# Decoder layer with 32 experts: first weight unit split sooner, expert outputs summed in PSUM, last down piece ordered by output halves

## What was changed

The first unit of the first block is split by ScalarE before it copies the transposed input, and the load of `mem` is issued after the second weight block instead of before it. Four PSUM banks are started with the residual by identity matmuls (some of the warm-up matmuls around the routing go), and all experts' put-back matmuls accumulate there: VectorE's additions to `h_s` go, and the final norm reads PSUM. The last down piece is multiplied by output halves; VectorE copies each half on its own, and the put-back matmuls of a half wait for that half alone. Other temporary results move to other banks.

```diff
--- before.py
+++ after.py
@@ -118,8 +118,8 @@
 P_UNIT = UNITS.index(("P", "cols", 0))
 O_UNIT = UNITS.index(("O0", "rows", 0))
 assert FRONT.index("PPM") == FRONT.index("PA") + 1 and FRONT.index("PA") % RING_SLOTS < RING_SLOTS - 1
-XE_BANK, PUT_BANK, ACT_BANK, DOWN_BANK, XET_BANK = 2, 3, 4, 5, 6
-BACK_BANKS = (4, 7, 3, 6)
+XE_BANK, PUT_BANK, ACT_BANK, DOWN_BANK, XET_BANK = 2, 5, 0, 5, 1
+SUM_BANKS = (3, 4, 6, 7)
 UNIT_SLOTS = 3
 UNIT_W = 1024
 
@@ -420,8 +420,8 @@
         act_turned = sem("act_turned")
         actT_ready = sem("actT_ready")
         y_ready = sem("y_ready")
+        left_done = sem("left_done")
         put_done = sem("put_done")
-        added = sem("added")
         stored = sem("stored")
 
         block = ctx.enter_context(nc.Block())
@@ -502,6 +502,7 @@
                     sp.dma_start(dst, ap).then_inc(got_block[n % RING_SLOTS], 16)
                 if name == "A":
                     sp.dma_start(rope[:], rope_c.rearrange("(b p) c -> p b c", p=P)).then_inc(got_rope, 16)
+                if name == "IQ":
                     sp.dma_start(mem_s[:], mem.rearrange("a (b p) d -> p (a b) d", p=P)).then_inc(got_mem, 16)
                 if name == "K":
                     consts = [(iota[:], iota_c), (before_f[:], before_c), (causal[:], causal_c), (fold[:], expert_c),
@@ -636,6 +637,7 @@
                 return bank(name)
 
 
+            split(0)
             act.wait_ge(dve_emptied, EMPTIED["gains"])
             for j in range(4):
                 t = empty(("xT", j))
@@ -643,10 +645,9 @@
                     k = 2 * j + c
                     ins = nc.scalar.activation(xT_hi[:, k, :], t[:, c * S:(c + 1) * S], ACT.Copy, scale=gT[:, k:k + 1])
                 ins.then_inc(xT_hi_ready, 1)
-                if j == 1:
-                    split(0)
-            for u in range(1, 4):
-                split(u)
+                if j == 1 or j == 2:
+                    split(j)
+            split(3)
             split(4)
             act.wait_ge(got_mem, 16)
             squares_of(mem_s, 8, 0)
@@ -829,14 +830,14 @@
                         nc.scalar.activation(actT, psum[:, ACT_BANK, :].rearrange("p (q c) -> p q c", c=P), ACT.Copy)\
                           .then_inc(actT_ready, 1)
                         copy_xeT(i + 1)
-                        act.wait_ge(piece_used, PIECES * (i + 1))
-                        nc.scalar.activation(y_s, psum[:, DOWN_BANK, :], ACT.Copy).then_inc(y_ready, 1)
 
 
             nc.scalar.activation(warm[:], eps_s[:], ACT.Sqrt)
             for b in range(B):
-                act.wait_ge(added, 4 * NE * rounds + 2 * (b + 1))
-                squares_of(h_s, 24, b).then_inc(last_squares, 1)
+                act.wait_ge(put_done, 3 + b)
+                both = psum[:, SUM_BANKS[2 * b]:SUM_BANKS[2 * b] + 2, :].rearrange("p a n -> p (a n)")
+                nc.scalar.activation(view(gate_area, 0, D), both, ACT.Square,
+                                     accum_out=st[:, 24 + b:25 + b]).then_inc(last_squares, 1)
                 act.wait_ge(last_squares, b + 1)
                 nc.scalar.activation(st[:, 28 + b:29 + b], st[:, 24 + b:25 + b], ACT.Sqrt, bias=eps_s[:, 0:1],
                                      scale=1.0 / D).then_inc(squares, 1)
@@ -1150,19 +1151,9 @@
             link(nc.vector.reduce_sum(rsm[:, 7:8], rt8[:, 1, 0:MAX_ROUNDS], AX.X))
             nc.vector.tensor_copy(rounds_i[:, :], rsm[0:1, 7:8]).then_inc(route_done, 1)
 
-            def take_back(n):
-
-                for j in range(4):
-                    b, hf = j // 2, j % 2
-                    cols = slice(hf * 512, hf * 512 + 512)
-                    dve.wait_ge(put_done, 4 * n + j + 1)
-                    nc.vector.tensor_tensor(h_s[:, b, cols], psum[:, BACK_BANKS[j], :], h_s[:, b, cols],
-                                            ALU.add).then_inc(added, 1)
-
-
             nc.vector.memset(putT, 0.0).then_inc(putT_ready, 1)
             dve.wait_ge(xe_turned, 1)
-            nc.vector.memset(y_s, 0.0).then_inc(y_ready, 1)
+            nc.vector.memset(y_s, 0.0).then_inc(y_ready, 2)
             dve.wait_ge(route_done, 1)
             rounds = rounds_of(dve)
             link_base = own[0]
@@ -1173,8 +1164,6 @@
                         i = r * NE + e
 
                         gather_columns(e + 1, i + 1)
-
-                        take_back(i)
 
                         for b in range(B):
                             nc.vector.tensor_scalar(put[:, b, :], iota[:], posm[:, b, bass.ds(e, 1)],
@@ -1193,19 +1182,22 @@
                         dve.wait_ge(lin_ready, 2 * i + 2)
                         nc.vector.tensor_tensor(act_s, lin, sig, ALU.mult).then_inc(act_ready, 1)
 
+                        dve.wait_ge(left_done, i + 1)
+                        nc.vector.tensor_copy(y_s[0:SLOTS, :], psum[0:SLOTS, DOWN_BANK, :]).then_inc(y_ready, 1)
+                        dve.wait_ge(piece_used, PIECES * (i + 1))
+                        nc.vector.tensor_copy(y_s[SLOTS:P, :], psum[SLOTS:P, DOWN_BANK, :]).then_inc(y_ready, 1)
+
                 nc.vector.tensor_scalar(posm[:], posm[:], -float(SLOTS), None, ALU.add).then_inc(dve_own, 1)
                 dve.wait_ge(dve_own, link_base + r + 1)
-            take_back(NE * rounds)
-
             for b in range(B):
                 dve.wait_ge(squares, 4 + b)
                 nc.vector.reciprocal(st[:, 30 + b:31 + b], st[:, 28 + b:29 + b]).then_inc(inverse, 1)
                 dve.wait_ge(inverse, 4 + b)
-                dve.wait_ge(added, 4 * NE * rounds + 2 * (b + 1))
+                dve.wait_ge(put_done, 3 + b)
                 dve.wait_ge(got_late, 32)
                 for hf in range(2):
                     cols = slice(hf * 512, hf * 512 + 512)
-                    nc.vector.scalar_tensor_tensor(out=fin[:, b, cols], in0=h_s[:, b, cols],
+                    nc.vector.scalar_tensor_tensor(out=fin[:, b, cols], in0=psum[:, SUM_BANKS[2 * b + hf], :],
                                                    scalar=st[:, 30 + b:31 + b], in1=gf_bc[:, cols], op0=ALU.mult,
                                                    op1=ALU.mult).then_inc(g_final, 1)
 
@@ -1505,8 +1497,20 @@
                 ins = nc.tensor.matmul(t[:, b * NE:(b + 1) * NE], parts_T[:, b, :], fold[:], start=True, stop=True)
             done(ins)
 
+            def bank_free(n):
+
+                last = [name for name, _ in JOBS if BANK[name] == n][-1]
+                pe.wait_ge(emptied[OWNER[last]], EMPTIED[last])
+
+            def begin_sum(b, hf):
+                bank_free(SUM_BANKS[2 * b + hf])
+                pe.wait_ge(dve_emptied, EMPTIED["out", b, hf])
+                nc.tensor.matmul(psum[:, SUM_BANKS[2 * b + hf], :], ident[:], h_s[:, b, hf * 512:hf * 512 + 512],
+                                 start=True, stop=False)
+
+            begin_sum(0, 0)
+            begin_sum(0, 1)
             t = fill("pos")
-            keep_busy(t_total, 7)
             pe.wait_ge(selected, 1)
             nc.tensor.matmul(t[:, 0:NE], before[:], sel[:, 0, :], start=True, stop=True)
             nc.tensor.matmul(t[:, NE:2 * NE], ones_b[:], sel[:, 0, :], start=True, stop=False)
@@ -1531,34 +1535,30 @@
                     ins = nc.tensor.transpose(psum[:, XET_BANK, q * P:(q + 1) * P], xe_s[:, q * P:(q + 1) * P], ident[:])
                 ins.then_inc(xe_turned, 1)
 
-            def put_back(n):
-
-
-                pe.wait_ge(y_ready, n + 1)
+            def put_back(n, last=False):
+
+
                 pe.wait_ge(putT_ready, n + 1)
-                for j in range(4):
+                for j in (0, 2, 1, 3):
                     b, hf = j // 2, j % 2
+                    if b == 0:
+                        pe.wait_ge(y_ready, 2 * n + 1 + hf)
                     part = slice(hf * SLOTS, (hf + 1) * SLOTS)
-                    nc.tensor.matmul(psum[:, BACK_BANKS[j], :], putT[part, b, :], y_s[part, :],
-                                     start=True, stop=True).then_inc(put_done, 1)
-
-            def bank_free(n):
-
-                last = [name for name, _ in JOBS if BANK[name] == n][-1]
-                pe.wait_ge(emptied[OWNER[last]], EMPTIED[last])
+                    ins = nc.tensor.matmul(psum[:, SUM_BANKS[j], :], putT[part, b, :], y_s[part, :], start=False, stop=last)
+                    if last:
+                        ins.then_inc(put_done, 1)
 
             bank_free(XE_BANK)
+            begin_sum(1, 0)
+            gather(0)
+            begin_sum(1, 1)
             bank_free(XET_BANK)
-            keep_busy(psum[:, XET_BANK, :], 3)
-            gather(0)
-            keep_busy(psum[:, XET_BANK, :], 3)
             turn_gathered(0)
+            keep_busy(psum[:, XE_BANK, :], 3)
             pe.wait_ge(dve_emptied, EMPTIED["total"])
             pe.wait_ge(act_emptied, EMPTIED["x2T", 1, 1])
             pe.wait_ge(parts_ready, 1)
             pe.wait_ge(got_parts, 24 * 16)
-            bank_free(PUT_BANK)
-            keep_busy(psum[:, PUT_BANK, :], 3)
```

(36 more changed lines are left out.)

## The program it belongs to

```python
xn = rmsnorm(h, norm_mix_g)
proj = xn @ w_in                         # queries, keys, values, indexer, pool input, memory queries
y_attn, y_pool, y_mem = ...              # sparse attention, causal pooling, attention into memory tokens
gates = sigmoid(xn @ w_gate + b_gate)    # three gates of 1024 channels
h = h + (gates[0]*(y_attn@w_proj_attn) + gates[1]*(y_pool@w_proj_pool) + gates[2]*(y_mem@w_proj_mem)) @ w_out
xt = rmsnorm(h, norm_ffn_g)
# top 4 of 32 experts for each token, gate = softmax of the four router logits
for e in range(32):                      # rows = the tokens that chose e
    hb  = xt[rows] @ w_up[e] + b_up[e]   # 1024 -> 2048
    glu = minimum(hb[:, :1024], 7);  lin = clip(hb[:, 1024:], -7, 7)
    act = glu * sigmoid(1.702*glu) * (lin + 1)
    h[rows] += gate * (act @ w_down[e] + b_down[e])
out = rmsnorm(h, norm_final_g)
```

## Baseline

| | |
|---|---|
| time, median of 3 runs | 1157.09 us (1156.27 to 1157.46) |
| profiled execution: its own time, span | 1156.16 us, 1154.4 us |
| TensorE busy | 1099.1 us (95%) |
| VectorE, ScalarE, GpSimd busy | 355.2, 234.6, 146.6 us |
| moved by DMA | 443.83 MB, mean 384 GB/s |
| chain that ended last | TensorE 65%, DMA 27%, VectorE 5%, ScalarE 2% |
| VectorE additions to `h_s` (L1159) | 132, 81.9 us in all |

### Its profile

The page is one execution under the profiler, slowest core; times in us unless marked ns, Lnnn a source line. Parts: engine busy times, 40 slices in busy tenths (PEclk is TensorE's granted clock), DMA queues, the critical chain, the costliest instruction groups (busy, mean ns, idle before and its releaser), DMA issues.

```text
span 1154.4 us, 14325 instructions
## 1 busy us (share of the span) xinstructions
PE 1099.1 (95%) x5720; PEld 507.8 (44%) x5720; DVE 355.2 (31%) x762; ACT 234.6 (20%) x429; POOL 146.6 (13%) x67
## 2 busy tenths in 40 slices
PE   8999999999999999999999999999999999999996
PEld 7889999843333333333333333333333333333332
DVE  4587575442222222222222222222222222222222
ACT  5454554421111111111111110111111111111112
POOL 5862667600000000000000000000000000000000
PEclk9999999999999999999999999999999999999999
DMA  9664447999999999999999999999999999999994
GB/s 354 240 215 146 167 147 310 364 414 415 426 427 428 429 428 427 427 428 427 429 428 427 429 428 429 430 428 429 427 428 430 429 428 429 428 429 429 429 427 192
DMA packets 50258, 443.83 MB, mean 384 GB/s; under 512 B 6138, under 2 KB 9644, under 8 KB 25644
## 3 DMA queue, kind: packets, MB, share of 16 engines
q1 hardware_dynamic: 48448, 442.17, 91.9%
q10 hardware_dynamic: 1772, 1.14, 0.3%
HBM read 441.66 MB, written 1.05 MB: 384 GB/s over the span
## 4 chain that ended last, share of the span: by engine, by line
PE 65%; DMA 27%; DVE 5%; ACT 2%; issue 1%; POOL 0%; SPq 0%; DVEq 0%; ACTq 0%
PE psum L1584 25%; PE psum L1265 15%; PE psum L1620 14%; DMA ring<-in_w_up 11%; DMA my_area<-in_w_up 9%; DMA xv_area<-in_w_up 6%; PE psum L1542 4%; DVE gate_area L1194 1%; DVE gate_area L1190 1%; DVE gate_area L1188 1%; PE psum L1607 1%; ACT gate_area L829 1%; PE psum L1593 1%; PE psum L1340 1%; PE psum L1362 1%
## 5 line engine op out<-in xcount | busy, mean ns | idle before, releaser
L1584 PE MATMUL psum<-ring,gate_area 128*64 128x512 f32 x1344 | 304.7, 595 | 15.0 <-DMA ring<-in_w_up 14.9
L1159 DVE TENSOR_TENSOR h_s<-psum,h_s 128x512 f32<-128x512 f32 x132 | 81.9, 683 | 411.2 <-PE psum L1542 411.2
L1584 PEld LDWEIGHTS psum<-ring,gate_area 128*64 128x64 f32 x1344 | 93.3, 137 | 213.0 <-issue 170.1
L590 POOL TENSOR_TENSOR unit_lo<-ring,unit_hi 128x1024 fp32r<-128x1024 f32 (+1 forms) x62 | 146.2, 2366 | 77.2 <-ACT unit_hi L623 77.1
L1620 PE MATMUL psum<-ring,gate_area 128*64 128x512 f32 x624 | 141.6, 594 | 4.6 <-ACT gate_area L829 4.6
L823 ACT ACTIVATE gate_area<-gate_area 128x512 f32<-128x512 f32 x32 | 20.1, 630 | 518.0 <-DVE gate_area L1186 518.0
L1186 DVE TENSOR_SCALAR gate_area<-psum 128x512 f32<-128x512 f32 x32 | 22.1, 692 | 276.2 <-PE psum L1593 276.2
L1620 PEld LDWEIGHTS psum<-ring,gate_area 128*64 128x64 f32 x624 | 44.2, 137 | 84.6 <-issue 79.6
L1584 PE MATMUL psum<-xv_area,gate_area 128*64 128x512 f32 x320 | 73.6, 595 | 6.9 <-DMA xv_area<-in_w_up 6.9
L623 ACT ACTIVATE unit_hi<-ring 128x1024 fp32r<-128x1024 f32 (+1 forms) x62 | 64.0, 1037 | 50.0 <-PE psum L1265 49.0
L1542 PE MATMUL psum<-pT_s,gate_area 64*128 64x512 f32 x264 | 65.6, 615 | 0.7 <-ACT pT_s L833 0.7
(11 more groups left out here) (241 smaller groups left out, 1128.5 us busy)
## 6 DMA issues: line engine op xcount, KB each, us to landing
ring<-in_w_up SPq DMA_DIRECT2D x84, 2048.0 KB, 28.7
ring<-in_w_down SPq DMA_DIRECT2D x39, 2048.0 KB, 34.6
xv_area<-in_w_up SPq DMA_DIRECT2D x20, 2048.0 KB, 30.4
my_area<-in_w_up SPq DMA_DIRECT2D x16, 2048.0 KB, 30.8
pl_area<-in_w_down SPq DMA_DIRECT2D x14, 2048.0 KB, 27.3
my_area<-in_w_down SPq DMA_DIRECT2D x7, 2048.0 KB, 30.2
ring<-in_w_gate SPq DMA_DIRECT2D x6, 2048.0 KB, 8.0
ring<-in_w_in SPq DMA_DIRECT2D x4, 2048.0 KB, 16.4
```

The costliest lines, as they stand in the source:

```text
L590: nc.gpsimd.tensor_tensor(lo, src, hi.bitcast(F32), ALU.subtract).then_inc(lo_ready, 1)
L1159: nc.vector.tensor_tensor(h_s[:, b, cols], psum[:, BACK_BANKS[j], :], h_s[:, b, cols], ALU.add).then_inc(added, 1)
L1584: ins = nc.tensor.matmul(psum[lo:lo + SLOTS, c, :], lhsT, w[:, at:at + 512], start=(k == 0), stop=False)
```

## A guess before measuring

The prediction took the weight stream, with DMA engines fully busy, to bound the expert loop, so only the two ends could move the time: 1157.1 - 1.3 (end) - 0.5 (start) = 1155.3 us, range 1153.7 to 1157.0.

## Timing with the edit

Slower: a run takes 1.8% more time than it did.

The changed kernel takes 1176.6 us (median of 4 runs, 1176.45 to 1176.66), the kernel before 1156.68 us on the same chip: ratio 1.0175, 95% interval 1.0162 to 1.0187. It is slower by 20 us, where 1155.3 us was forecast. The traced execution has a span of 1174.8 us, 20.4 us more than before.

A forecast was written before the change was run, and what follows sets the result against it.

The forecast's parts named there:

- a gain of 1.3 us at the end: After the last down piece: left half copied while the right is multiplied, squares of the final norm 1.2 to 1.3 us sooner.
- 0.5 us at the start: TensorE's first projection: splitting unit one before the input copies lets it begin sooner, counted 0.5 us, between 0 and 1.
- nothing counted for the expert loop: Expert loop: weight stream sets the pace, so dropping VectorE's 132 additions or starting a put-back sooner gains nothing.
- the slower case that was named: Start and routing: late first block delays ScalarE's input copies, thinner warm-up lowers TensorE's clock; 1160 us, chance of slower 0.05.

## Afterwards

### Why the prediction was wrong

The forecast was 1155.3 us, a gain of 1.3 us at the end and 0.5 us at the start, with nothing counted for the expert loop. The kernel took 1176.6 us against 1156.7 before.

**The main cause: the last down piece is multiplied by output halves, and so TensorE's two halves no longer work side by side all the time.** A matmul of this stage has only 64 output slots, and writes to one half of the partitions (the left or the right half below); the trace has two records for each. In the kernel before, neighbours write to different halves, and TensorE runs them at the same time. The weight loads of the changed kernel show it (timeline: start us, duration us; x counts the loads). In the first down piece (`pl_area`), halves in turn, two loads begin in each 0.43 us; in the last piece (`ring`), by halves, one begins, five times, and then two or three:

```profile
667.18 0.15 PEld L1618 LDWEIGHTS psum<-pl_area,gate_area 128*64 128x64 f32 x2 [0.28 <-issue]
667.61 0.15 PEld L1618 LDWEIGHTS psum<-pl_area,gate_area 128*64 128x64 f32 x2 [0.28 <-issue]
668.03 0.14 PEld L1618 LDWEIGHTS psum<-ring,gate_area 128*64 128x64 f32 x1 [0.28 <-issue]
668.46 0.14 PEld L1618 LDWEIGHTS psum<-ring,gate_area 128*64 128x64 f32 x1 [0.29 <-issue]
668.89 0.14 PEld L1618 LDWEIGHTS psum<-ring,gate_area 128*64 128x64 f32 x1 [0.29 <-issue]
669.32 0.14 PEld L1618 LDWEIGHTS psum<-ring,gate_area 128*64 128x64 f32 x1 [0.29 <-issue]
669.75 0.14 PEld L1618 LDWEIGHTS psum<-ring,gate_area 128*64 128x64 f32 x1 [0.29 <-issue]
670.18 0.19 PEld L1618 LDWEIGHTS psum<-ring,gate_area 128*64 128x64 f32 x3 [0.29 <-issue]
670.61 0.19 PEld L1618 LDWEIGHTS psum<-ring,gate_area 128*64 128x64 f32 x2 [0.23 <-issue]
```

A record takes its 0.43 us whether a partner runs beside it or not, so a lone one wastes half of the engine. A load stands one record ahead of its matmul: by the starts of the matmul records four of the left half (668.46 to 669.75 us) run alone, and the first of the right half starts beside the fifth, at 670.18. From there on the right half stays four records behind, into the next expert's first up piece, whose last four records (675.38 to 676.67) run alone in their turn. So the two pieces take 20 steps of 0.43 us instead of 16, and four steps are 1.72 us. The measured growth is 1.75 us for an expert: 27.2 us became 28.95. The Trainium skill, page "TensorEngine Tiling (Array Packing)", section "Key Properties", says that different tiles can execute weight loads and matmuls in parallel; the trace agrees, with sixteen records in 3.60 us in turn and in 5.37 us by halves, at the end of the program where no next expert overlaps.

Three runs pin it down. With the halves in turn again and the rest of the change kept, the kernel took 1153.9 us. With the order by halves alone in the kernel before, it took 1179.6 us. With the halves in turn but other chunks of the activation (the blocks of it that are loaded as weights) beside each other it was 1154.0 us, so it is the halves and not a shared weight chunk.

**The step that failed: "frees engines that the loop doesn't wait for, so I count nothing for the loop".** The forecast took the weight stream to set the pace of the loop, and so put the loop's term at nothing. It looked at what the change takes away from the loop (VectorE's additions) and not at what it does to TensorE, the engine that is next in line. The reordering of one piece's matmuls was taken as free, with the piece's length unchanged; it costs 1.75 us on TensorE in every expert, and the loop grew by 21.2 us.

**The slack was read from the wrong place.** The DMA engines were fully busy from 300 us on, and TensorE's busy share was falling, so the loop was called bound by the weights. But the table has TensorE busy for 295 of the 300 us from 300 to 600 us, and by the landing of the DMAs nine pieces had been loaded when the first expert's up matmuls began (240.30 us). TensorE worked off this stock: up to about 670 us an expert took TensorE's own 27.2 us, and only then the weights' 29.36. Over the loop that is 28.26 us for an expert, from the first copy of the transposed activation (259.69 us) to the last (1135.80), 31 intervals. So TensorE had 1.06 us to spare for an expert, not 29.36 - 27.2 = 2.2. The change spends 1.75. The same stretch takes 897.3 us after and 876.1 before, 21.2 us more: the first 15 intervals pay the 1.75 us each, 26.5 us in all, and the 16 later ones, most of which took 29.36 us and now take 28.95, give 5.3 us of it back. In the changed kernel no matmul of the loop waits for a weight load by DMA. With the loop 0.95 us sooner and the end 0.15 us longer, the 21.2 us make the 20.4 by which the spans differ.

**The start was right in kind, and half of what came.** Splitting the first unit before the input copies was counted as 0.5 us, between 0 and 1. The first block lands at 9.85 us, the first projection begins at 12.39 instead of 13.98, and the first expert 0.96 us sooner (239.34 instead of 240.30). Where the rest of the 1.6 us went on the way to the first expert was not followed. The block did hold ScalarE up a little: its copies of the input begin at 10.50 us, where they began at 9.98. But the split began 1.58 us sooner (9.85 instead of 11.43), and that decided. The thinner warm-up around the routing left the granted clock at 1.00.

**The end was right in the part that was looked at, and wrong in the sum.** The left half of the last output was to be copied while the right one was still being multiplied. From the last down matmul to the squares of the norm 1.2 to 1.3 us were to go; 3.18 became 1.99 us, so 1.19 went. But the way to get there, the left half first, makes the last piece 1.77 us longer (5.37 instead of 3.60). From the start of that piece to the squares the kernel before takes 6.78 us, the changed one 7.36, and the one with the halves in turn again 6.44. Even in the last expert, where an early half was to shorten the path, the order by halves loses 0.58 us: 1.19 gained and 1.77 paid.

**What the change is worth without the order by halves** is 2.85 us by the medians (1153.88 against 1156.73). The traces of these two differ by 2.2 us: the last expert's copy of the activation stands 1.41 us earlier (the first one 1.0), and the end from there is 0.79 us shorter.

The range, 1153.7 to 1157.0 us, would have held that kernel, though with the start and the end of other sizes than forecast, and was far off the one that was timed; the slower case that was named (a late block and a lower clock, 1160 us) isn't what happened: the clock stayed at 1.00.

### What to carry to other kernels

When two matmuls use different halves of the array, their order is part of their cost: before reordering, see in the weight loads whether they begin two by two, and keep neighbours on different halves. The slack of an engine behind a saturated stream is taken over the whole loop, from the first step to the last, and not from the late stretch where the engine already waits; DMA engines that are fully busy don't yet set the pace while there is a stock of loaded pieces to work off. A finer split for an earlier start pays only if the stage that is split doesn't grow by more than the earlier start gains: here 1.19 us was gained and 1.77 paid.

### What the runs showed of the hardware that was not expected

- TensorE's halves can get out of step, and matmuls then begin out of program order: the next expert's first up matmul (L1584) begins at 671.96 us, before three records of the down piece that precede it in the program (L1618 at 672.38, 672.81 and 673.24). The Trainium skill, page "TensorE: Matmul & The Clock Gate", section "The mechanism", says that matmuls start and end strictly in program order; by the starts in this trace, matmuls on different halves don't.
- The right half joins in only after four records of the left one, out of eight, and at the next piece the left half goes on while three records of the right one are left to start. The distance was four records wherever the order was by halves: in the middle of the loop, at the end of the program (four records alone, four pairs, four alone in the 5.37 us), and in the run with both down pieces by halves (1187.1 us). What sets it, and whether it holds for other shapes, no run here measured.
- The cost is one for getting out of step, not one for every piece: with both down pieces by halves (1187.1 us, one run, against 1176.6) an expert grew by 0.33 us more, not by another 1.75.
